# Squares of x from the turned x, more homes for early weights, and the score mask added by VectorE

### Which function is being tuned?

```python
xn   = rms_norm(x, attn_norm_w)                 # x: 512 x 2048 float32
proj = xn @ w_in                                # q, k, v (1024 columns each), gate_b, gate_c, hc
q, k = rope(rms_norm(q, q_norm_w)), rope(rms_norm(k, k_norm_w))   # 8 heads, 2 halves of 64
sc   = where(key_chunk <= q_chunk, q @ k.T / sqrt(64), -1e30)     # chunks of 64 tokens
a    = softmax(sc[0]) - lam * softmax(sc[1])
attn = rms_norm(a @ v, subln_w) * (1 - lam_init)
conv = gate_b * causal_conv3(gate_c * hc, conv_w)
h    = x + concat([attn, conv]) @ w_out
out  = h + (silu(rms_norm(h) @ w_gate) * (rms_norm(h) @ w_up)) @ w_down     # D_FF = 5632
```

### Which lines change?

The squares of x are taken by ScalarE from the turned x as it arrives and added up by VectorE; four small matmuls against a column of ones give the row sums. The four row loads are gone, and the key rows are no longer scaled by the row factor: it enters through the epsilon of the key norm. The first K tile is loaded, rounded and subtracted in two blocks. Three more homes are open to weights before Q and C, and three ring homes of the K stream open before K's end. The mask row is spread once and added by VectorE as it copies the scores to SBUF; maximum and exponential read that copy. One later transpose (`gated_turn`) is moved by one unit. x arrives in two layouts, in which every X unit is contiguous.

```diff
+RAW_PLACES += [("keys", n, 0, UNIT_OF["Q0", 3]) for n in range(2)] + [("low", 0, 0, UNIT_OF["Q0", 3])]
+RAW_PLACES += [("q", 0, 0, UNIT_OF["Q1", 0]), ("soft", 0, 0, UNIT_OF["C0", 0])]
+STREAM_FREE = {0: UNIT_OF["K0", 5] + 1, 2: UNIT_OF["K0", 5] + 1, 4: UNIT_OF["K0", 6] + 1}
+RAW_PLACES += [("ring", n, STREAM_FREE.get(n, K_END), NEVER) for n in range(STREAM)]
-for _w in "T0 K0 K1 T1 F K2 F F K3 T2 S0 F K4 S1 F K5 T3 S2 F K6 S3 F K7".split():
+for _w in "T0 K0 K1 T1 F K2 F F K3 F T2 K4 F F K5 F F T3 K6 F F K7".split():
-GATED_TURN_AT = {("C1", 2, 2): 0, ("B1", 0, 0): 1}
+GATED_TURN_AT = {("C1", 3, 2): 0, ("B1", 1, 0): 1}
...
+                sp.dma_start(xt_raw[0][:, 0, :], x_t[:, 0:SEQ]).then_inc(s_xt_first[0], 16)
+                for b in range(2):
+                    sp.dma_start(dst[:, b * NB:(b + 1) * NB], w_k[0][:, b * NB:(b + 1) * NB]).then_inc(s_k_first[b], 16)
...
+            def x_square(k):
...
+                act.activation(dst[:, :], xt_raw[n % XT][:, k % UK, :], ACT.Square).then_inc(s_xsq, 1)
...
+            def x_sum(k):
...
+                dve.tensor_tensor(xt_sum[:, :], xt_sum[:, :], xt_sq[k % 2][:, :], ALU.add).then_inc(s_xsum, 1)
+            def row_means():
+                dve.wait_ge(s_ssq, 1)
+                dve.tensor_scalar(x_ms[:, :], bank[:, SSQ_BANK, 0:ST], 1.0 / D, EPS, ALU.mult, ALU.add).then_inc(s_ms, 1)
+                dve.wait_ge(s_ms, 1)
+                dve.tensor_scalar(x_eps[:, :], x_ms[:, :], EPS, None, ALU.mult).then_inc(s_ms, 1)
...
             def k_rotate(b, pair):
...
-                ins = dve.tensor_scalar(k_rstd[:, n % 2, :], k_ssq[:, :], 1.0 / DK, EPS, ALU.mult, ALU.add)
-                ins.then_inc(s_kms, 1)
...
                 rotate(view[0], view[1], view[0], tables[0], tables[1], s_krot, 4 * n)
+                if n == 0:
+                    row_means()
+                    dve.wait_ge(s_ms, 2)
+                dve.wait_ge(s_kms, 3 * n + 1)
+                for t in range(2):
+                    ins = dve.tensor_scalar(k_rstd[:, n % 2, 8 * t:8 * t + 8], k_ssq[:, 8 * t:8 * t + 8], 1.0 / DK,
+                                            x_eps[:, 2 * pair + t:2 * pair + t + 1], ALU.mult, ALU.add)
+                    ins.then_inc(s_kms, 1)
...
             def softmax_peak(h):
...
-                dve.tensor_reduce(peak[:, e:e + 1], bank[:, SCORE_BANKS[e], :], AX.X, ALU.max).then_inc(s_peak, 1)
+                dve.tensor_tensor(masked[:, e, :], bank[:, SCORE_BANKS[e], :], mask[:, :], ALU.add).then_inc(s_masked, 1)
+                dve.wait_ge(s_masked, h + 1)
+                dve.tensor_reduce(peak[:, e:e + 1], masked[:, e, :], AX.X, ALU.max).then_inc(s_peak, 1)
...
             def scores(h):
...
-                pe.matmul(bank[:, SCORE_BANKS[h % 2], :], ones_r[:, :], mask_r[:, :], start=True, stop=False)
-                ins = pe.matmul(bank[:, SCORE_BANKS[h % 2], :], q_diag[:, h, :], k_t[:, h, :], start=False, stop=True)
+                ins = pe.matmul(bank[:, SCORE_BANKS[h % 2], :], q_diag[:, h, :], k_t[:, h, :], start=True, stop=True)
...
+            def row_sums():
...
+                for t in range(ST):
+                    ins = pe.matmul(bank[:, SSQ_BANK, t:t + 1], xt_sum[:, t * P:(t + 1) * P], ones_col[:, :], start=True, stop=True)
```

More of the change, by code:

```diff
@@ L211, in halo_keep, with build @@
     return keep
-def build(nc, x, x_t, columns, line_in, w_k, w_in, w_out, w_gate, w_up, w_down, rope_cs, out):
+def build(nc, x, x_u, x_t, columns, line_in, w_k, w_in, w_out, w_gate, w_up, w_down, rope_cs, out):
     K = 1024
@@ L231, in build @@
     halo_t = at("halo_t", region(2 * K), [P, KT, QUAD])
-    mix_t = at("mix_t", region(4 * K), [P, KT, OWN])
+    mix_area = region(4 * K)
+    mix_t = at("mix_t", mix_area, [P, KT, OWN])
     ring = region(RING * 4 * UNIT)
@@ L239, in build @@
     hid_t = at("hid_t", keys + 8 * K, [P, FT, OWN])
-    rot_b = at("rot_b", region(4 * K), [P, 2, NB])
+    rot_b_area = region(4 * K)
+    rot_b = at("rot_b", rot_b_area, [P, 2, NB])
     rot = region(16 * K)
@@ L250, in build @@
     probs = at("probs", soft + 10 * K, [P, 2, NB])
+    masked = at("masked", rot_b_area, [P, 2, NB])
     q_a = at("q_a", soft, [OWN, WIDTH])
@@ L267, in build @@
     g_nat = at("g_nat", conv_area, [OWN, 2, NB])
-    k_sq = [at("k_sq0", conv_area, [P, 2, NB]), at("k_sq1", soft + 8 * K, [P, 2, NB])]
+    k_sq = [at("k_sq0", mix_area, [P, 2, NB]), at("k_sq1", soft + 8 * K, [P, 2, NB])]
     b_area = region(2 * K)
@@ L281, in build @@
                  at("halo_part2", mixed_area, [P, NB])]
-    areas = {"ring": ring, "rot": rot, "q": q_area, "keys": keys, "soft": soft}
+    areas = {"ring": ring, "rot": rot, "q": q_area, "keys": keys, "soft": soft, "low": bottom_area}
     def home(place):
@@ L294, in build @@
     xt_hi = [at(f"xt_hi{n}", home(("ring", i)), [P, UK, SEQ], F32R) for n, i in enumerate(XT_HI)]
-    x_nat = [at("x_nat0", soft, [P, D]), at("x_nat1", q_area, [P, D])]
+    xt_sq = [at(f"xt_sq{n}", mix_area + n * 2 * K, [P, SEQ]) for n in range(2)]
+    xt_sum = at("xt_sum", h_area, [P, SEQ])
     small = region(12 * K)
@@ L310, in build @@
     ones = at("ones", b_area, [1, P])
-    line = at("line", conv_area, [1, LINE + SEQ])
+    ones_col = at("ones_col", b_area + 4 * P, [P, 1])
+    line = at("line", soft + 8 * K, [1, LINE + SEQ])
     sel = col("sel", [P, 2, OWN])
[L313 to L316, removed]
+    mask = col("mask", [P, SEQ])
     cs = col("cs", [P, 2, ST, DK])
@@ L331, in build @@
     half_power = col("half_power", [P, 16])
-    x_ssq = col("x_ssq", [P, ST])
+    x_ms = col("x_ms", [P, ST])
+    x_eps = col("x_eps", [P, ST])
     x_rstd = col("x_rstd", [P, ST])
@@ L349, in z_bank @@
         return bank[:, k % X_BANKS, :].rearrange("p (h q) -> p h q", q=OWN)
-    LINE_BANK = 7
+    LINE_BANK, SSQ_BANK = 7, 3
     sem = nc.alloc_semaphore
@@ L358, in build @@
     s_ones = sem("ones_made")
-    s_x = [sem(f"x_loaded{t}") for t in range(ST)]
     s_raw = [sem(f"w_raw_loaded{n}") for n in range(len(RAW_PLACES))]
@@ L376, in build @@
     s_tables = sem("rope_tables_made")
-    s_ssq = sem("row_ssq_made")
+    s_xsq = sem("turned_x_squares_made")
+    s_xsum = sem("turned_x_squares_added")
+    s_ssq = sem("row_ssq_summed")
+    s_ms = sem("row_mean_squares_made")
     s_rstd = sem("row_rstd_steps")
@@ L380, in build @@
     s_xt_first = [sem(f"first_turned_x_loaded{n}") for n in range(2)]
-    s_k_first = sem("first_k_tile_loaded")
+    s_k_first = [sem(f"first_k_tile_loaded{b}") for b in range(2)]
     s_k_hi = sem("k_weights_hi_made")
@@ L406, in build @@
     s_scores = sem("scores_ready")
-    s_mask = sem("mask_rounded")
-    s_ones_r = sem("ones_rounded")
+    s_mask = sem("mask_spread")
+    s_masked = sem("scores_masked")
     s_peak = sem("peak_steps")
@@ L451, in source @@
         if b[0] == "X":
-            return x.rearrange("(t p) (m d) -> m p t d", p=P, d=NB)[m]
+            return x_u[m]
         return SOURCE[b[0]][int(b[1:]), m]
@@ L465, in x_half, with k_made @@
         return tiles[SLOT[UNIT_OF["X0", j // 2]]][:, :].rearrange("p (t d) -> p t d", d=NB)[:, :, cols]
+    def k_made(n):
+        return n + 2
     def k_rows(tiles, u, kk):
@@ L478, in wait_k_rows @@
     def wait_k_rows(engine, u, kk):
-        if u == 0 and kk == 0:
-            engine.wait_ge(s_k_first, 16)
-        else:
+        if u > 0 or kk > 0:
             engine.wait_ge(s_raw[SLOT[u]], 16 * SLOT_TURN[u])
@@ L510, in load_first @@
                 dst = w_raw[SLOT[0]]
[L511 to L514, removed]
+                sp.dma_start(xt_raw[0][:, 0, :], x_t[:, 0:SEQ]).then_inc(s_xt_first[0], 16)
+                for b in range(2):
+                    sp.dma_start(dst[:, b * NB:(b + 1) * NB], w_k[0][:, b * NB:(b + 1) * NB]).then_inc(s_k_first[b], 16)
+                sp.dma_start(xt_raw[0][:, 1, :], x_t[:, SEQ:2 * SEQ]).then_inc(s_xt_first[1], 16)
+                sp.dma_start(dst[:, half:2 * half], w_k[0][:, half:2 * half]).then_inc(s_raw[SLOT[0]], 16)
                 src = x_t[:, 2 * SEQ:UK * SEQ].rearrange("p (k s) -> p k s", s=SEQ)
                 sp.dma_start(xt_raw[0][:, 2:UK, :], src).then_inc(s_xt[0], 16)
[L518 to L521, removed]
             assert LOADS[:2] == [("T", 0), ("U", 0)]
@@ L557, in _ @@
                                    ALU.mult).then_inc(s_own, k1 - k0)
[L559 to L564, removed]
             pool.wait_ge(s_vectors, 1)
@@ L577, in k_norm @@
                 ts = slice(2 * pair, 2 * pair + 2)
-                pool.wait_ge(s_kms, 2 * n + 2)
+                pool.wait_ge(s_kms, 3 * n + 3)
                 pool.tensor_tensor(k_rstd[:, n % 2, :], k_rstd[:, n % 2, :], half_power[:, :], ALU.pow).then_inc(s_krstd, 1)
@@ L584, in k_norm @@
                                    ALU.mult).then_inc(s_knorm, 1)
-            for b in range(2):
-                for pair in range(2):
-                    k_norm(b, pair)
+            k_norm(0, 0)
+            pool.wait_ge(s_ms, 2)
```

(89 more changed lines are left out.)

18 lines of the change are left out of this document (2 added, 16 removed).

### Where does the old version spend its time?

One profiled execution on the slowest core, in us unless ns is written; L12 is line 12 of the kernel. 1 busy time (PEld: TensorE's weight loads), 2 busy tenths in 40 slices (PEclk: granted clock), 3 DMA queues, 4 the chain that ended last, 5 costly groups with the idle time before them and its releaser, 6 DMA issues.

```text
span 688.8 us, 7178 instructions; the slowest of 8 cores (681.9 to 688.8 us)
## 1 busy us (share of the span) xinstructions
PE 544.8 (79%) x2614; PEld 250.8 (36%) x2614; DVE 146.9 (21%) x223; ACT 127.0 (18%) x193; POOL 46.1 (7%) x53
## 2 busy tenths in 40 slices
PE   4999999999999999899976566666666566676565
PEld 2888873232337778333321122121112111121111
DVE  3423349545352101331110010010100100000000
ACT  4334542323233222122100010010100100000000
POOL 2001218400110000000000000000000000000000
PEclk9999999998999999999999999999999999999999
DMA  8989959999799998999999999999999999999994
GB/s 240 325 270 333 336 190 323 338 338 338 225 306 344 326 349 293 297 335 336 341 345 332 328 346 337 334 344 332 343 342 335 343 330 343 343 340 338 331 339 166
DMA packets 32643, 219.90 MB, mean 319 GB/s; under 512 B 3617, under 2 KB 3617, under 8 KB 6690
## 3 DMA queue, kind: packets, MB, share of 16 engines
q1 hardware_dynamic: 32240, 218.64, 94.8%
q10 hardware_dynamic: 370, 0.82, 0.5%
HBM read 218.92 MB, written 0.52 MB: 319 GB/s over the span
## 4 chain that ended last, share of the span: by engine, by line
SPq 44%; PE 36%; DMA 10%; DVE 5%; issue 3%; ACT 1%; POOL 0%; DVEq 0%; ACTq 0%; POOLq 0%
SPq L499 44%; PE bank L1259 6%; DMA w_raw<-in_w_gate 5%; DMA w_raw<-in_w_down 4%; PE bank L1173 4%; PE bank L1174 4%; PE bank L1175 4%; PE bank L1242 4%; PE bank L1211 2%; PE bank L1230 2%; PE bank L1212 2%; PE bank L1213 2%; PE bank L1246 2%; PE bank L1296 1%; DMA w_raw<-in_w_k 1%
## 5 line engine op out<-in xcount | busy, mean ns | idle before, releaser
L1259 PE MATMUL bank<-w_raw,fn_t 128*64 128x512 f32 x704 | 166.0, 599 | 70.7 <-DMA w_raw<-in_w_up 36.6
L1259 PE MATMUL bank<-w_raw,hid_t 128*64 128x512 f32 x352 | 86.8, 612 | 51.0 <-DMA w_raw<-in_w_down 51.0
L1259 PEld LDWEIGHTS bank<-w_raw,fn_t 128*64 128x64 f32 x704 | 50.8, 136 | 177.5 <-issue 177.3
L658 ACT ACTIVATE bottom<-bank 64x512 f32<-64x512 f32 x40 | 23.8, 594 | 346.9 <-PE bank L1259 344.2
L1259 PEld LDWEIGHTS bank<-w_raw,hid_t 128*64 128x64 f32 x352 | 26.0, 138 | 111.1 <-issue 111.1
L1173 PE MATMUL bank<-k_hi,xt_hi 128*128 128x512 f32 x128 | 50.6, 395 | 5.7 <-DVE w_lo L851 5.7
L1174 PE MATMUL bank<-w_lo,xt_hi 128*128 128x512 f32 x128 | 50.3, 393 | 0.0
L1175 PE MATMUL bank<-k_hi,xt_lo 128*128 128x512 f32 x128 | 50.3, 393 | 0.0
L875 DVE TENSOR_TENSOR resid<-bank,resid 64x512 f32<-64x512 f32 x8 | 5.5, 683 | 141.2 <-PE bank L1259 141.2
L1242 PE MATMUL bank<-w_raw,own_t 128*64 128x512 f32 x128 | 34.0, 628 | 0.0
L1259 PE MATMUL bank<-w_raw,mix_t 128*64 128x512 f32 x128 | 30.5, 622 | 1.1 <-DVE mix_t L1030 1.1
(11 more groups left out here) (134 smaller groups left out, 422.3 us busy)
## 6 DMA issues: line engine op xcount, KB each, us to landing
w_raw<-in_w_gate SPq DMA_DIRECT2D x44, 1024.0 KB, 33.6
w_raw<-in_w_up SPq DMA_DIRECT2D x44, 1024.0 KB, 33.0
w_raw<-in_w_down SPq DMA_DIRECT2D x44, 1024.0 KB, 34.4
w_raw<-in_w_in SPq DMA_DIRECT2D x40, 1024.0 KB, 21.1
w_raw<-in_w_out SPq DMA_DIRECT2D x16, 1024.0 KB, 16.4
w_raw<-in_w_k SPq DMA_DIRECT2D x7, 1024.0 KB, 15.0
x_nat<-in_x SPq DMA_DIRECT2D x4, 1024.0 KB, 14.1
w_raw<-in_x SPq DMA_DIRECT2D x4, 1024.0 KB, 17.5
```

The source lines that it names most:

```text
L658: act.activation(bottom[:, n % 2, :], bank[OWN:P, BANK[name], :], ACT.Copy).then_inc(s_bottom, 1)
L1259: ins = pe.matmul(dst, operand[:, k, :], w_raw[SLOT[u]][:, kk * NB:(kk + 1) * NB], start=k < 2, stop=k >= last - 1)
```

### How fast was the old version?

| | |
|---|---|
| time, median of 3 runs | 688.16 us (687.35 to 710.22) |
| profiled execution, its own time | 690.43 us |
| its span, slowest core (core 5) | 688.8 us; all cores 681.9 to 688.8 |
| TensorE busy | 544.8 us (79%) |
| VectorE, ScalarE, GpSimd busy | 146.9, 127.0, 46.1 us |
| DMA | 219.90 MB, mean 319 GB/s |
| chain that ended last | SyncE queue 44%, TensorE 36%, DMA 10%, VectorE 5% |
| `k_hi` round, 128x1024 (L637) | 1054 ns each |
| `w_lo` subtract, 128x1024 (L851) | 1237 ns each |
| loads `x_nat<-in_x` | 4 of 1024 KB |

### What happened to the run time?

Slower: a run takes 1.1% more time than it did.

| | before | after |
|---|---|---|
| time, median | 688.16 us | 695.78 us |
| ratio to before | | 1.0107 (1.0090 to 1.0125) |
| spans of the 8 cores, profiled execution | 681.9 to 688.8 | 686.3 to 692.6 |
| DMA | 219.90 MB | 215.72 MB |
| TensorE, VectorE busy | 544.8, 146.9 us | 566.8, 164.3 us |

A forecast was written before the change was run, and what follows sets the result against it. TensorE's way to the X units was taken as the bound, the weight stream after it. Terms 1.9 + 3.4 + 1.25 + 3 - 2.5 - 1 were summed to about 6 us off 688.2, giving 682.5 us, range 676.5 to 688.

The forecast's parts named there:

- What bounds the kernel: Weight stream sets the pace from about 300 us; before that it waits for TensorE, so TensorE's way to the X units counts.
- the start, first K tile in halves: Start of K: half of the 1.05 us round, half of the 1.24 us subtract and some transfer saved, about 1.9 us.
- late key chain with the row sums: Turns of the keys: mean squares some 3 us later, GpSimd's power 3.21 us; a 2.5 us loss with row-sum matmuls.
- mask matmuls gone, VectorE's copy added: Softmax: eight mask matmuls of 0.42 us go, about 3.4 gained; VectorE's score copy delays the first combination by about 1.
- stall and low clock at the transpose of the gated rows: Before that transpose a 1.25 us stall goes, and behind it the low clock on the halo matmuls, about 3 us.
- the strongest way to the other side: Later key chain brings a low clock in the Q units, longer softmax chain stalls TensorE again: about 690 us; no chance given.

### Why was the prediction wrong?

**The main cause.** The change puts VectorE's mean squares of the keys behind three rotation steps, so GpSimd's power (mean squares to -0.5), and with it the turns of the keys on TensorE, comes late. Moving them ahead again, with the row sums taken a little earlier and everything else kept, brings the kernel from 1.0107 to 0.9993 (0.9978 to 1.0007) of the time before, and the end of the X units (x rows weighted by the attention, the last work of TensorE before the weight stream sets the pace) from 277.8 to 269.8 us. In the kernel before, moving that one instruction back behind the rotation steps makes the X units end 7.4 us later on the cores whose clock was not held at 0.81.

**What bounds the kernel: right.** The prediction said that the stream is stopped by TensorE at the X units, so that only TensorE's way there counts. The end of the X units moved by 7.0 us, the time by 7.4 (1.07% of 688.2). They moved together in three variants of the kernel after as well; against the kernel before, 4.2 and 4.4 us with the mask alone back in matmuls, -1.0 and -0.5 with the mean squares alone ahead again, -3.8 and -4.3 with both. Loading the 4 MB of x rows again and taking the additional homes away left the kernel at 1.0115 (1.0095 to 1.0136), beside 1.0107 for the kernel after, where 12 us at the stream's rate would have been 1.7%. In that kernel alone the two part, 4.9 and 7.9 us; why stays open.

**Where the forecast and the measurement part.** The forecast put the X units about 6 us earlier, and they ended 7.0 later. On the mean of the eight cores, in us, earlier or later than in the kernel before:

| term | forecast | measured |
|---|---|---|
| the start, first K tile in halves | 1.9 earlier | 1.8 earlier |
| late key chain with the row sums, start of Q to the turn of q | 2.5 later | 8.7 later (43.0 for 34.2) |
| mask matmuls gone, VectorE's copy added | 2.4 earlier | 2.7 later |
| stall and low clock at the transpose of the gated rows | 4.25 earlier | 2.65 earlier |

The last two rows are read between the turn of q (the transpose of the rotated queries) and the end of the X units: 135.2 us before, 135.2 after, 132.5 after with the mask back in matmuls. The key chain explains the slowdown; the miss of 13 us is about half its work, and the other half that of the two terms below it. (Added up, the forecast's terms give 682.1 us and not 682.5.)

**The step that failed: 2.5 us for the late key chain.** On core 0, from the start of Q to the turn of q, TensorE took 34.3 us before (102.11 to 136.39) and 42.3 after (100.48 to 142.75), 8.0 more: 0.9 for the row sums, 2.3 more before the first turn, 3.6 more before the third, about 1.6 at the low clock behind that one (1.94 for 1.06, 1.78 for 1.08), less 0.3 for a wait before the fourth turn that is gone. The prediction had the power some 3 us later, and for the first pair of keys that was right (2.8 us against the end of K). But it took the delay of the first turn and stopped there. It missed three things:

- The delay comes round again, since VectorE works in order. The first stall made Q0, the first half of Q, end late; VectorE waited 2.68 us for Q0's low rows, and the third pair of keys stood behind that. Its multiply ends 5.2 us later than before (125.44 for 120.28): 1.6 from that wait, 2.8 from this pair's own mean squares, which also come after the rotation, and 0.8 from longer instructions.
- The power now runs beside other work of VectorE, and instructions of both took longer: power 3.77 us instead of 3.22, multiply 2.68 instead of 1.90, two small mean squares of VectorE 2.02 us in place of 0.36. The Trainium skill, "SBUF — State Buffer", section "Who interferes with whom", says that VectorE and GpSimd share one pair of ports, which the first to use it holds for a whole instruction, so that the other waits. The trace agrees: the stretched pair starts while GpSimd's multiply runs, and VectorE's reductions, which the page says never contend, stay at 1.20 to 1.22 us throughout.
- The stalls bring a low clock, which lengthens the matmuls behind them. The prediction had this among its rivals, as the strongest way to the other side, together with stalls in the softmax chain, at about 690 us. That rival is what happened; its size was too small.

**The second step: 3.4 us gained by the mask matmuls, about 1 lost.** The matmuls did go (0.42 us from start to next start, eight times), but VectorE's added copy cost more: with the mask back in matmuls the X units end 2.8 us earlier, whether the mean squares are moved ahead or not, and the time falls from 1.0107 to 1.0064, or from 0.9993 to 0.9937. The prediction saw the first combination of the softmax halves (1.64 us measured on core 0). It missed the fifth, which waits behind VectorE's summing up of the product H0: 2.00 us, and then about 3.2 us at the low clock, added up from the five groups of matmuls behind it (0.65 for 0.43, 1.98 for 1.08, 1.94 for 1.06, 1.86 for 1.12, and 1.58 for 1.08 of the combination itself). On four of the eight cores the low clock was shorter, and the way from the turn of q to the X units 1.6 us less.

**The third step: 1.25 us of stall and 3 us of low clock at the transpose of the gated rows.** The stall did go. But the low clock behind it was read on one core: in the kernel before, the granted clock between 160 and 180 us is 0.83 on cores 3 and 5, 0.91 on core 2 and 1.00 on the other five. The way from the turn of q to the X units is 3.2 us longer on the first two than on those five, 1.6 on core 2, and so the low clock was worth 1.0 on the mean of the cores. And with the mask on VectorE a wait and a low clock came back at the fifth combination.

**The start: right.** 1.9 us were forecast from the first K tile in halves. On core 0 the first K matmul starts 1.13 us earlier (11.76 to 10.63), and K ends 1.6 earlier.

The terms add up on core 0 too: 1.6 earlier at the end of K, 8.0 later to the turn of q, 1.8 later from there to the X units, together 8.2, which is what the end of the X units moved by (270.54 to 278.73). With the mean squares ahead of the rotation again and the mask back in matmuls, the rest of the change is a gain, 0.9937 (0.9921 to 0.9954), and the X units end 3.8 us earlier than before. That the forecast of 6 us is not far from this is chance: it counted 2.4 as a gain from the mask, which costs 2.7.

### What carries over to other kernels?

When a step moves back in a chain between engines, follow it for a whole round: which engine works in order behind a wait that the delay will lengthen, and what it now runs beside. An engine at a low busy share can still end a wait; add the work to the one place where its result is waited for soonest, not to the average. Read a clock or a stall that carries a term on all cores before counting it.

### What did the runs show of the hardware?

- A stall of TensorE can cost as much again behind it: on core 0 the matmuls behind the 2.00 us stall ran near half speed for some 7 us, 3.2 us more than at the full clock. The stall's length does not decide it alone: after a 3.31 us stall the clock of core 0 stayed at 1.00, and after one of 1.25 us it fell on three cores of eight.
- The granted clock has another state that lasts, between the two levels: 0.81 from 140 to 250 us in the kernel with only the mean squares late, though TensorE had no gap in that time, in both of its profiled executions, on four cores in one and on all eight in the other. In the first of them all eight cores had the 3.83 us stall, so the stall does not decide this either. It was also 0.81 on cores 0 and 1 of the kernel after from 300 to 420 us, where the stream sets the pace and it cost little: from the X units to the end they took 413.9 and 412.8 us, the other six 409.3 to 413.9. The Trainium skill, "TensorE: Matmul & The Clock Gate", section "Seeing it yourself", describes a limiter of peak current that takes a whole die to 13/16. The level agrees; here pairs of cores of one die were held while the other two ran at 1.00, so the measurement differs in that. Of the other executions only the mean clock of each core is on record. All nine of the kernel with only the mean squares late have cores at 0.953 or less; of the kernel after and the two variants of it that keep the late mean squares it is 6 of 14, and of the kernel before, run again, 3 of 20, there without a longer time. What sets it off stays open.
